# A tenth place for each layer's first expert chunk, and the scatter and residual of a last block put between its chunks

### What does this kernel compute?

```python
for l in range(DEPTH):                        # DEPTH = 2
    shift, scale, gate = adaln(c, ada_mix_w[l], ada_mix_b[l])
    h = modulate(x, shift, scale)
    y = ab_mixer(h, ...) if l % 2 == 0 else retention_mixer(h, ...)
    x = layer_norm(ALPHA * x + (1.0 + gate) * y, ln_mix_g[l], ln_mix_b[l])
    shift, scale, gate = adaln(c, ada_ffn_w[l], ada_ffn_b[l])
    h = modulate(x, shift, scale)
    y = hier_moe(h, ...)
    x = layer_norm(ALPHA * x + (1.0 + gate) * y, ln_ffn_g[l], ln_ffn_b[l])

def hier_moe(h, ...):                         # best of 4 groups, best 2 of its 8 experts
    ...
    for e in range(32):
        y = (silu(hf @ wg[e]) * (hf @ wu[e])) @ wd[e]
        acc = acc + cw[e][:, None] * y
```

### What was edited?

Each layer's chunk 0 gets a place of its own, used once a layer (`spare`): in layer 0 in `ln_g`, `ln_b` and two rows of `gates`, in layer 1 in 2048 columns of `M` and two rows of `gates`. It is loaded in four pieces, one for each expert. The other 47 chunks go round the nine places, so the first load that waits for a used chunk is the eleventh, and it waits for two used chunks. For the room, layer 0's `ln_g` and `ln_b` are loaded behind chunk 10, and two rows of `gates` are cleared and given their bias there too. In the last block of a layer the scatter of the block before stands behind the first gate chunk, and the residual's two halves behind the second gate chunk and the first up chunk. The places' order in layer 1, the raw tiles of the retention weights, `h_lo` and the late modulation buffers move to other columns. Two semaphores of the router become one.

```diff
 PLACES = 9
 SPLIT_PLACE = 8
 LAYER_CHUNKS = CHUNKS * QUADS
-PIECED = 3
-PLACE_ORDER = ((3, 4, 0, 1, 7, 5, 8, 6, 2), (3, 4, 5, 7, 6, 8, 0, 1, 2))
+PIECED = 4
+SPARE_AT = (3 * KD + 4, 3 * KD + 6, 4 * KD, 4 * KD + 2)
+PLACE_ORDER = ((3, 4, 0, 1, 7, 5, 8, 6, 2), (5, 4, 3, 7, 6, 8, 0, 1, 2))
 MIXED = (2, 7)
 
 
...
                 return W[:, 5888 + D * (n % RING):5888 + D * (n % RING + 1)]
             if n in (DIRECT, DIRECT + 5, DIRECT + 6, DIRECT + 7):
                 return (hflat[:, D:2 * D], M[:, 1856:2880], M[:, 2888:3912], M[:, 15360:16384])[(0, 5, 6, 7).index(n - DIRECT)]
-            at = 10240 + D * (n % RING) if n < LATE else 22528 + D * (n % 2)
+            at = 10240 + D * (n % RING) if n < LATE else 14336 + D * (n % 2)
             return (M if n < LATE else W)[:, at:at + D]
 
         def sums(n):
...
 
 
         mixed = {0: hflat[:, 0:D], 2: M[:, 0:D]}
-        w_raw = [W[:, 12288 + 2048 * j:14336 + 2048 * j] for j in range(3)]
+        w_raw = [W[:, at:at + 2048] for at in (20480, 22528, 12288)]
         w_raw_out = [M[:, 2048 * j:2048 * (j + 1)] for j in range(4)]
         def part_raw(n):
 
...
             c, i = q // 4, q % 4
             return 3 * c + i - 1 if c < RET_CHUNKS else 3 * RET_CHUNKS - 1 + q - 4 * RET_CHUNKS
         h_hi = rounded("h_hi", "W", 18432, 2048)
-        h_lo = rounded("h_lo", "W", 20480, 2048)
+        h_lo = rounded("h_lo", "W", 16384, 2048)
         decay = W[:, 8192:10240].rearrange("p (h t) -> p h t", h=RH)
         rope_r = [W[:, 10240 + 512 * j:10752 + 512 * j].rearrange("p (h c) -> p h c", h=RH) for j in range(4)]
         v1 = M[:, 0:4096].rearrange("p (t c) -> p t c", t=TT)
...
         places = [[run[:, D * e:D * (e + 1)] for run in runs[at] for e in range(PER_QUAD // len(runs[at]))]
                   for at in range(PLACES - 1)]
         places.append([M[:, 5120 + D * e:5120 + D * (e + 1)] for e in range(PER_QUAD - 1)] + [gates[:, 0, :]])
+        spare = ([ln_g[:, :], ln_b[:, :], gates[:, 2, :], gates[:, 3, :]],
+                 [M[:, 1024:2048], M[:, 2048:3072], gates[:, 1, :], gates[:, 2, :]])
 
         def pieces(l, n):
 
-            if l == 0 and n < PIECED:
+            if n == 0 or l == 0 and n < PIECED:
                 return PER_QUAD
-            return 2 if PLACE_ORDER[l][n % PLACES] in (SPLIT_PLACE,) + MIXED else 1
+            return 2 if PLACE_ORDER[l][(n - 1) % PLACES] in (SPLIT_PLACE,) + MIXED else 1
 
         def chunk(l, n):
 
-            ring = n % PLACES
+
+            if n == 0:
+                return spare[l], spare_ld, 16 * PER_QUAD * (l + 1)
+            ring = (n - 1) % PLACES
             loads = sum(pieces(layer, m) for layer in range(l + 1)
-                        for m in range(ring, LAYER_CHUNKS if layer < l else n + 1, PLACES))
+                        for m in range(ring + 1, LAYER_CHUNKS if layer < l else n + 1, PLACES))
             return places[PLACE_ORDER[l][ring]], chunk_ld[ring], 16 * loads
 
         dense_gu = W[:, 0:4096].rearrange("p (u k f) -> p u k f", u=2, k=KD)
...
                 sp.dma_start(ln_g[:, :], lng_d[s].partition_broadcast(P)).then_inc(ln_ld, 16)
                 sp.dma_start(ln_b[:, :], lnb_d[s].partition_broadcast(P)).then_inc(ln_ld, 16)
 
-            def load_piece(n, e):
-
-                assert n < PIECED
-                dst, ld, _ = chunk(0, n)
-                src = (wg_d, wu_d)[n // 2][e, :, D * (n % 2):D * (n % 2 + 1)]
+            def load_piece(l, n, e):
+
+                assert n < (PIECED, 1)[l]
+                dst, ld, _ = chunk(l, n)
+                src = (wg_d, wu_d)[n // 2][EXPERTS * l + e, :, D * (n % 2):D * (n % 2 + 1)]
                 sp.dma_start(dst[e], src).then_inc(ld, 16)
 
             def chunk_src(l, n):
...
 
             def load_chunk(l, n):
 
-                if n >= PLACES:
+                if n > PLACES:
                     sp.wait_ge(chunk_used, LAYER_CHUNKS * l + n - PLACES + 1)
-                at = PLACE_ORDER[l][n % PLACES]
+                at = PLACE_ORDER[l][(n - 1) % PLACES]
                 if at == SPLIT_PLACE:
                     load_three(l, n)
                     load_fourth(l, n)
...
             load_conv(2)
             w_o = a["ab_w_out"][0].rearrange("(k p) n -> p k n", p=P)
             sp.dma_start(M[:, 7168:10240].rearrange("p (k n) -> p k n", k=3), w_o[:, 0:3, :]).then_inc(out_ld, 16)
-            load_ln(0)
             for n in range(SOON, 6 * KD):
                 if n == 3 * KD + RING:
                     sp.wait_ge(conv_ps, CT)
...
                 if n == 5 * KD - 2:
                     sp.wait_ge(conv_ps, 2 * CT)
                 load_ada(n)
+                if n in SPARE_AT:
+                    load_piece(0, 0, SPARE_AT.index(n))
                 if n >= 5 * KD - 2 and n % 2 == 0 and n < 5 * KD + 6:
-                    load_piece(0, (n - 5 * KD + 2) // 2)
+                    load_piece(0, 1, (n - 5 * KD + 2) // 2)
             sp.wait_ge(conv_ps, 3 * CT)
             for n in range(6 * KD, 7 * KD):
                 load_ada(n)
                 if n % 2 == 0:
-                    load_piece(1, n % KD // 2)
+                    load_piece(0, 2, n % KD // 2)
             sp.wait_ge(oT_ps, 1)
             for n in range(DIRECT, DIRECT + 4):
                 load_ada(n)
-                load_piece(2, n - DIRECT)
+                load_piece(0, 3, n - DIRECT)
             load_ada(DIRECT + 4)
             sp.wait_ge(conv_used, 2 * CT)
             load_ada(DIRECT + 5)
             sp.wait_ge(third_ps, 6)
             load_ada(DIRECT + 7)
-            load_chunk(0, 3)
+            load_chunk(0, 4)
             sp.wait_ge(y_ps, 4)
             load_ada(DIRECT + 6)
-            load_chunk(0, 4)
             load_chunk(0, 5)
+            load_chunk(0, 6)
             sp.wait_ge(x_ready, 2)
-            load_chunk(0, 6)
+            load_chunk(0, 7)
             sp.wait_ge(third_ps, LATE_M)
-            for n in range(7, LAYER_CHUNKS):
+            for n in range(8, LAYER_CHUNKS):
                 load_chunk(0, n)
+                if n == PLACES + 1:
+                    load_ln(0)
+                    sp.wait_ge(zeroed, 2)
+                    for s in (2, 3):
+                        sp.dma_start(gates[0:1, s, :], ada_b[s][2 * D:3 * D].unsqueeze(0)).then_inc(small_ld, 16)
 
             w_in = rows8(a["ret_w_in"][0])
             w_o1 = a["ret_w_out"][0].rearrange("(k p) n -> p k n", p=P)
...
                     load_part(2 * c + 4)
             assert late == BLOCKS
             load_ln(2)
+            load_piece(1, 0, 2)
             load_part(RAW_PARTS)
             load_part(RAW_PARTS + 1)
 
             sp.wait_ge(w_lo_ready, 2 * RET_PARTS)
-            load_chunk(1, 0)
+            load_chunk(1, 1)
             load_part(RAW_PARTS + 2)
             load_part(RAW_PARTS + 3)
             sp.wait_ge(w_lo_ready, 2 * RAW_PARTS - 4)
             sp.wait_ge(ret_ps, 2 * RET_CHUNKS)
-            load_chunk(1, 1)
+            load_chunk(1, 2)
             load_part(RAW_PARTS + 4)
             sp.wait_ge(ada_used, sums(BLOCKS))
-            load_chunk(1, 2)
+            load_chunk(1, 3)
             sp.wait_ge(part_used, halves_used(2 * (RET_PARTS + 3) + 1))
-            load_chunk(1, 3)
+            load_chunk(1, 4)
             sp.wait_ge(ryT_ps, RH)
-            load_chunk(1, 4)
+            load_chunk(1, 5)
             sp.wait_ge(w_lo_ready, 2 * (RET_PARTS + 7) - 4)
-            load_three(1, 5)
+            load_three(1, 6)
+            sp.wait_ge(w_lo_ready, 2 * (RET_PARTS + OUT_PARTS) - 4)
+            load_piece(1, 0, 0)
+            load_piece(1, 0, 1)
             sp.wait_ge(y_ps, 8)
-            load_chunk(1, 6)
+            load_chunk(1, 7)
+            sp.wait_ge(x_ready, 5)
+            load_piece(1, 0, 3)
             sp.wait_ge(third_ps, THIRDS)
-            load_fourth(1, 5)
-            for n in range(7, LAYER_CHUNKS):
+            load_fourth(1, 6)
+            for n in range(8, LAYER_CHUNKS):
                 load_chunk(1, n)
             load_ln(3)
             dense_loads(1)
...
                     at = 2 * SUBLAYERS + 2 * s + u
                     act.dma_start(vector_rows[at:at + 1, :], src.unsqueeze(0)).then_inc(small_ld, 16)
             act.wait_ge(zeroed, 1)
-            for s in range(SUBLAYERS):
+            for s in (0, 1):
                 act.dma_start(gates[0:1, s, :], ada_b[s][2 * D:3 * D].unsqueeze(0)).then_inc(small_ld, 16)
 
 
...
                 q = QUADS * l + i
                 b = q % 2
 
+                def between(i, n):
+
+
+                    if i == 1 and n == 1:
+                        pe.wait_ge(third_ready, (8, 12)[l])
+                    if i and n == (0 if i == QUADS - 1 else 1):
+                        for h in range(2):
+                            scatter(q - 1, 1 - b, h)
+                    if i == QUADS - 1 and n in (1, 2):
+                        for t in range(TT):
+                            pe.wait_ge(x_full, 4 * l + t + 1)
```

(33 more changed lines are left out.)

### What did one profiled run look like?

One profiled execution on the slowest core, in us unless ns is written; L12 is line 12 of the kernel. 1 busy time (PEld: TensorE's weight loads), 2 busy tenths in 40 slices (PEclk: granted clock), 3 DMA queues, 4 the chain that ended last, 5 costly groups with the idle time before them and its releaser, 6 DMA issues.

```text
span 881.1 us, 11981 instructions
## 1 busy us (share of the span) xinstructions
PE 770.1 (87%) x5016; PEld 517.6 (59%) x5016; DVE 379.7 (43%) x711; ACT 208.2 (24%) x413; POOL 113.0 (13%) x53
## 2 busy tenths in 40 slices
PE   4798989799988888787989899989879999888874
PEld 1476864476645553533767788868666666635531
DVE  0576976720111101107789868996831111101004
ACT  0126530130101100102315335554221111101100
POOL 1000430010000000403297300000020000000210
PEclk9899999999998998989999999989989999988996
DMA  9999699999999999995875768689659999999993
GB/s 352 394 388 352 221 332 395 410 408 409 409 409 409 409 409 409 409 393 182 315 247 200 262 237 325 248 345 409 269 221 410 409 409 409 409 409 410 409 399 123
DMA packets 94546, 307.75 MB, mean 349 GB/s; under 512 B 9061, under 2 KB 10118, under 8 KB 94362
## 3 DMA queue, kind: packets, MB, share of 16 engines
q1 hardware_dynamic: 92248, 306.71, 90.1%
q10 hardware_dynamic: 2242, 0.25, 0.2%
HBM read 305.89 MB, written 1.05 MB: 348 GB/s over the span
## 4 chain that ended last, share of the span: by engine, by line
PE 49%; DMA 27%; DVE 7%; SPq 6%; POOL 6%; ACT 3%; issue 2%; DVEq 0%; ACTq 0%; POOLq 0%
DMA W<-in_moe_w_up 11%; PE PS L1110 8%; PE PS L1075 7%; DMA W<-in_moe_w_gate 6%; SPq L570 5%; PE PS L1085 4%; PE PS L1145 4%; PE PS L1217 3%; PE PS L1400 2%; PE PS L1398 2%; PE PS L1399 2%; DMA M<-in_moe_w_gate 2%; PE PS L1445 2%; PE PS L1447 2%; PE PS L1446 2%
## 5 line engine op out<-in xcount | busy, mean ns | idle before, releaser
L1075 PEld LDWEIGHTS PS<-M,x 128*128 128x128 f32 x512 | 123.2, 335 | 7.4 <-issue 5.8
L1075 PE MATMUL PS<-M,x 128*128 128x128 f32 x512 | 126.2, 407 | 1.4 <-DVE M L1686 1.4
L1110 PE MATMUL PS<-W,M 128*32 128x256 f32 x1456 | 100.9, 392 | 14.6 <-DMA W<-in_moe_w_gate 8.4
L1712 DVE TENSOR_TENSOR M<-M,PS 128x256 f32<-128x256 f32 x16 | 6.7, 421 | 217.9 <-ACT M L800 217.9
L1110 PEld LDWEIGHTS PS<-W,M 128*32 128x32 f32 x1456 | 53.9, 112 | 57.5 <-issue 25.5
L1478 DVE TENSOR_TENSOR w_lo<-W,w_hi 128x1024 fp32r<-128x1024 f32 x50 | 77.4, 1585 | 9.0 <-ACT w_hi L922 9.0
L1398 PE MATMUL PS<-w_hi,h_hi 128*128 128x512 f32 x176 | 70.9, 403 | 4.7 <-DVE w_lo L1478 4.6
L792 ACT ACTIVATE M<-PS,mod_c 128x128 f32<-128x128 f32 x128 | 48.2, 457 | 102.3 <-PE PS L1075 102.3
L800 ACT ACTIVATE M<-PS 128x256 f32<-128x256 f32 x16 | 6.1, 384 | 273.0 <-PE PS L1110 273.0
L922 ACT ACTIVATE w_hi<-W 128x1024 fp32r<-128x1024 f32 x50 | 51.6, 1058 | 78.5 <-PE PS L1400 41.1
L1399 PE MATMUL PS<-w_lo,h_hi 128*128 128x512 f32 x176 | 69.3, 394 | 0.0
(11 more groups left out here) (293 smaller groups left out, 1098.7 us busy)
## 6 DMA issues: line engine op xcount, KB each, us to landing
W<-in_moe_w_up SPq DMA_DIRECT2D x18, 2048.0 KB, 21.2
W<-in_moe_w_gate SPq DMA_DIRECT2D x18, 2048.0 KB, 22.0
W<-in_moe_w_down SPq DMA_DIRECT2D x17, 2048.0 KB, 23.6
W<-in_ret_w_in SPq DMA_DIRECT2D x24, 1024.0 KB, 6.4
M<-in_ada_mix_w SPq DMA_DIRECT2D x27, 512.0 KB, 8.1
M<-in_ada_ffn_w SPq DMA_DIRECT2D x24, 512.0 KB, 6.3
W<-in_ada_ffn_w SPq DMA_DIRECT2D x24, 512.0 KB, 5.2
W<-in_ada_mix_w SPq DMA_DIRECT2D x20, 512.0 KB, 9.0
```

The lines of the kernel that those rows point to most:

```text
L1075: ins = pe.matmul(o, xk[:, t, k, :], sel[b][:, t].rearrange("p e s -> p (e s)"), start=(t == 0), stop=(t == TT - 1))
L1110: ins = pe.matmul(PS[SLOTS * e:SLOTS * (e + 1), GU, FE * u:FE * (u + 1)], xselT[:, k, SLOTS * e:SLOTS * (e + 1)], w[e][:, FE * kk:FE * (kk ...
```

### What were the times without the change?

| what | before |
|---|---|
| median of 3 runs | 883.08 us (880.29 to 883.97) |
| the profiled execution's own time | 882.97 us |
| its span | 881.1 us |
| TensorE busy | 770.1 us (87%) |
| VectorE busy | 379.7 us (43%) |
| ScalarE busy | 208.2 us (24%) |
| GpSimd busy | 113.0 us (13%) |
| mean granted TensorE clock | 0.943 |
| moved by DMA | 307.75 MB, 349 GB/s over the span |

### What did the forecast say?

The prediction took both expert stages to be bound by transfers; gains of 3.4 and 2.5 us for the place and 1.4 and 2 us for the order summed to 9.3 us, giving 874.0 us, range 869.5 to 880.5 us.

### Faster or slower?

Faster: a run takes 0.58% less time than it did.

| what | before | after |
|---|---|---|
| median | 882.08 us (7 runs, 879.59 to 883.97) | 874.61 us (7 runs, 874.23 to 877.64) |
| the profiled execution's own time and span | 882.97, 881.1 us | 877.33, 875.5 us |
| TensorE busy in the span | 770.1 us | 754.9 us |
| mean granted TensorE clock | 0.943 | 0.959 |
| moved by DMA | 307.75 MB, 349 GB/s | 307.75 MB, 351 GB/s |

After over before, the ratio of the times is 0.9942, with a 95% interval of 0.9920 to 0.9964: 3.2 to 7.1 us faster. The medians are 7.5 us apart. The kernel before was timed again with the experiments, 23 times on each of two chips, and had medians of 880.9 and 880.5 us there. The seven times of the changed kernel stand in two groups, at 874.2 to 874.6 and at 877.2 to 877.6 us; the profiled execution is of the second.

What follows compares the result with a forecast made beforehand.

Steps and rivals of the forecast that it cites:

- Both expert stages end with their stream of weights: Both layers' expert stages: bound by transfers, a 2.1 MB chunk costs 5.13 us at 409 GB/s, stage ends when last chunk lands.
- Two broadcasts of gains moved into layer 0's stream cost 2.6 us: Layer 0: two gain loads, 1.05 MB, move from 61 us into the full stream and cost 2.6 us.
- The forecast for the place in layer 0: Layer 0: one chunk out of the stream, -5.1 us, with the two gain loads moved in, net -2.5 us.
- the later wait for a used chunk costs nothing in layer 0: Layer 0: the stream is still backed up when the first wait ends, so waiting later costs nothing.
- The first load that waits for a used chunk comes 1.7 us later: Layer 1: that load waits for the second used chunk, not the first, 659.48 for 657.75, costing 1.7 us.
- The last block's order gives another 1.4 us in layer 0 and 2 us in layer 1: Last blocks: scatter and residual done between chunks disappear, gaining about 1.4 us in layer 0 and 2 us in layer 1.
- the down chunks' landing as a cap: Last blocks: the down chunks' own landing limits the order's gain to about 1.4 us in layer 0, 2 us in layer 1.
- Layer 1's term of 3.4 us for the place: Layer 1: one chunk out of the stream, -5.1 us, later first wait, +1.7 us, net -3.4 us.
- The strongest way to the other side: Both stages start late, from early pieces among modulation loads and layer 1's fourth piece: 887 us; chance of slower 0.07.

### Why was the prediction right, and which of its terms failed?

The forecast was 874.0 us in 869.5 to 880.5, and the median 874.6. The forecast gain of 9.3 us was too large: by medians it was 7.5 us, and 6.2 us against 23 later executions of the kernel before (874.7 for 880.9 on the same chip); by the ratio it was 3.2 to 7.1 us. That the time came within 0.6 us of the forecast was in part luck: the forecast took its gain from 883.1 us, a median of three, which stands 1.0 to 2.6 us above the larger sets.

**Both expert stages end with their stream of weights: right, and the main cause of the gain.** The stream runs at 409 GB/s from early in each expert stage almost to its end, and one chunk of 2.1 MB fewer in it is the only part of the change that the times can tell from nothing. With the extra place alone and the last blocks in their old order the kernel took 875.4 us and stood at 0.9948 of the time before (0.9926 to 0.9971), as the full change does (0.9942). Most of it was made in layer 0: the ways from a layer's first gate product to its last block's first down product got 4.3 us shorter there with the place alone and 1.0 us in layer 1. The HBM Reference in the Trainium skill (section Specifications (TRN2)) has about 425 GB/s for a core that streams alone, and about 358 GB/s a core when its neighbour streams too. This kernel runs on one core, and the page's slices of the stream have 408 to 411 GB/s: above the shared figure, and 4% under the first.

**Two broadcasts of gains moved into layer 0's stream cost 2.6 us: right.** With one row of each in their place the kernel took 872.1 us for 874.7, and layer 0's way from its first gate product to its last block's down product was 203.6 us for 206.3 to 207.3. The forecast for the place in layer 0 was 2.5 us; the way to the down product got 3.3 and 4.3 us shorter in the two traces of the change, 4.3 us with the place alone. That the later wait for a used chunk costs nothing in layer 0 was right too: the transfers ran on at 403 to 411 GB/s from 172 to 196 us, before and after.

**The first load that waits for a used chunk comes 1.7 us later: right.** In layer 1 it was sent 3.7 us behind the first gate product, for 2.0 us before. The gap in the transfers just ahead of it, on which this step rested, was still there (windows at a share of 0.34 and 0.00 from 646 to 650 us).

**The last block's order gives another 1.4 us in layer 0 and 2 us in layer 1: this is the step that failed.** The prediction moved scatter and residual (4.0 and 3.6 us) between the chunks and had the down chunks' landing as a cap, and set the cap too high. With the order alone, in the kernel before, nothing was gained that can be measured (0.9995, 0.9976 to 1.0014); its trace has 0.6 us in layer 0 and 0.5 us in layer 1. The up products did end sooner, but then TensorE waited 1.95 and 2.08 us for the first down chunk, which landed only about half a microsecond before the kernel before had used it. The work that was moved had hidden behind that transfer already. With the place in, the order is worth 0.8 to 1.4 us in single traces of layer 1, nothing in layer 0 (207.3 and 206.3 us with it, 206.3 without), and 0.7 us in the medians (874.7 for 875.4), which the intervals cannot tell from nothing.

**Layer 1's term of 3.4 us for the place was oversized.** It was 5.1 us for a chunk fewer, less 1.7 us for the later wait. The way to the down product got 1.0 us shorter with the place alone, and 1.8 and 2.5 us with the order too. One reason is the end: in the kernel before that product waited for VectorE (0.79 us) and not for the stream. The other is the stream itself. From layer 1's first gate product to the landing of the last block's first down chunk, where TensorE waited for it, it took 202.5 us with the new order and the old places, and 200.6 and 201.2 us with the change: 1.3 to 1.9 us less, not 3.4. From the first load that waited for a used chunk to that landing the 38 chunks of the old places took 200.6 us, and the 37 of the change 196.9 and 197.5 us, which is 3.1 to 3.7 us less and not 5.1. The transfers of the change are slower for a while 17 to 21 us behind that load (the last number is the rate in GB/s):

```profile
672.00:674.00 2.00, 2.00 (x44) 1.42 (x37) 0.36 (x1) 0.00 (x0) 0.00 (x0) 1.00 1.00 342
674.00:676.00 2.00, 2.00 (x23) 0.99 (x16) 0.00 (x0) 0.00 (x0) 0.00 (x0) 1.00 0.98 317
```

The second trace has 322 and 332 GB/s there, and the kernel with the order alone 410 and 412. At 409 GB/s that is 0.8 us of transfers, an estimate from these rates. Why they are slower was not tested.

**A part of the end that was not in the sum: the granted clock.** Two executions of the changed kernel had their first down chunk landed at 852.0 and 852.3 us, and ended 3.3 us apart. In one the granted clock was 0.50, the lower of its two levels (1.2 for 2.4 GHz), from 852 to 860 us, in the other 1.00. The kernel before had 0.50 there too, from 860 to 866 us. Between the last up chunk's products and the first down product TensorE was idle for 1.8 to 2.9 us in all three; which executions fall was not settled. With more products put into that block the clock stayed at 1.00 in both kernels, but it did so with the place alone too, without them. In the Trainium skill, TensorE: Matmul & The Clock Gate (Part 1, What's actually happening) names these two levels and calls the lower one the default, which activity lifts; the windows here show the two levels, and no run here settles what lifts or lowers the clock in this block.

**The strongest way to the other side did not come, but the way between the layers was not shorter either.** Four more transfers among the modulation loads were to delay layer 0's first gate product: it started at 180.2 to 181.9 us in the five traces with the new place, and at 180.9 to 181.4 us in the three without. The piece that is sent only after layer 1's residual was to hold back layer 1's first gate product: from the first product that gathers tokens to it, all eight traces have 7.8 us. But from layer 0's last scatter to layer 1's first gate product the five traces with the new place took 254.2 to 255.1 us, and the three without 255.1, 252.7 and 252.2. The 255.1 us is the trace of the kernel before that stands in this document, and it holds a stretch at the lower clock that the other two do not have (the third number from the right, before and after):

```profile
580.00:600.00 20.00, 18.73 (x76) 15.26 (x76) 17.33 (x38) 8.85 (x16) 0.00 (x0) 0.83 0.88 350
580.00:600.00 20.00, 20.00 (x95) 16.46 (x94) 18.68 (x38) 9.15 (x15) 0.00 (x0) 1.00 0.98 385
```

It made that part of the mixer 2.4 us longer. One of the five traces with the new place lost 2.3 us in the same part, and the other four lost 1.6 us to a stretch at the lower clock near 490 us, which none of the three without the place has. So the new place may cost some 2 us of granted clock between the layers, which a comparison with this one trace of the kernel before does not show; eight traces do not tell that from chance.

What stays open: how much of the spread between executions is this clock, whether the change makes its stretches at the lower level more frequent, why layer 1's stream gained less than a chunk, and whether the order alone has a small gain, at most 0.24% by its interval.

### What carries over to other kernels?

Where a stage is bound by a stream of loads, what counts is bytes taken out of the busy stream and put into a gap; price the change in bytes, and count what has to move into the stream to make room. Before moving work from between two loads, look at when the next load that TensorE needs lands: if the work ends just then, it was hidden, and moving it buys a wait. Two terms that each end at the same landing must not be added. For differences under 1%, compare the granted clock stretch by stretch in several traces of both kernels before a cause is read from one pair.

### What did the runs show of the hardware?

- One product in float32 of 128x128 by 128x512 leaves two records in the trace, and takes about 0.9 us at a granted clock of 1.00 (three took 2.74 us); sized by its records it looks half as long.
- One and the same kernel ended 3.3 us apart with the first down chunk landing 0.3 us apart: at a granted clock of 0.50 the down products and the scatter behind it took 3.64 and 3.78 us, at 1.00 they took 1.92 and 1.98 us.
- In the last block of layer 1 of the changed kernel, from 842 to 854 us, the transfers moved 381 to 397 GB/s in windows of 2 us, with a busy share of 1.03 to 1.06, for 409 GB/s in the stretches before it.
